# An encoder layer with a 32-expert mixture: TensorE's order in front of the expert loop, row-tiled biases, and 4 MB weight transfers from expert 10 on

### What is the reference?

```python
h = h + mixer(rmsnorm(h, g_mix))                 # ends with  concat(rmsnorm(o_fox), rmsnorm(o_mla)) @ w_o
h = h + cross_attention(rmsnorm(h, g_mem_q), rmsnorm(mem, g_mem_kv), w_mem_q, w_mem_kv, w_mem_o)  # 4 heads of 128
t = rmsnorm(h, g_ffn)
logits = t @ w_router + b_router                 # 32 experts, top 4, softmax over those
y = 0
for e in range(32):
    gu = t @ w_gate_up[e] + b_gate_up[e]         # (1024 x 2048)
    gate = minimum(gu[:, :1024], 7.0)
    up = clip(gu[:, 1024:], -7.0, 7.0)
    act = gate * sigmoid(1.702 * gate) * (up + 1.0)
    y = y + gates[:, e:e + 1] * (act @ w_down[e] + b_down[e])   # w_down[e] is 1024 x 1024
out = rmsnorm(h + y, g_final)
```

### What was edited?

`fills()`, `CROSS` and the orders of TensorE, VectorE and ScalarE in the output projection, the cross attention and the router are changed; two of the `wo` products move into the end of the attention loop. The bias tables are stored as four groups of 32 partitions, and the four bias products of the next expert (gate and up, two column halves each) are issued together at the end of an expert, each over 32 partitions; the wait for the gathered rows moves ahead of them. `y_start` becomes one group of four products over 32 partitions each and moves from expert 0 to expert 1. From expert 10 on every matrix is one transfer of 4 MB (32 KB for each partition) that waits until the whole buffer has been used; expert 31's last up half and its down matrix stay in 1 MB pieces. The core of the diff:

```diff
+HALVES = EARLY + 1
...
-CROSS = [("mq", 0), ("mq", 1), ("cS", 0), ("mq", 2), ("cS", 1), ("mq", 3), ("cS", 2), ("cT", 0), ("cS", 3), ("cT", 1),
-         ("cPV", 0), ("cT", 2), ("out", 0), ("cPV", 1), ("cT", 3), ("out", 1), ("cPV", 2), ("cPV", 3), ("out", 2)]
+CROSS = [("mq", 0), ("mq", 1), ("cS", 0), ("mq", 2), ("cS", 1), ("cT", 0), ("cS", 2), ("mq", 3), ("cPV", 0), ("cT", 1),
+         ("cS", 3), ("cT", 2), ("cPV", 1), ("out", 0), ("cPV", 2), ("cT", 3), ("out", 1), ("cPV", 3), ("out", 2)]
...
+        if q == HEADS + 1:
+            order.append(("wo", 1))
...
+        if q == HEADS:
+            order.append(("wo", 0))
...
-    stage("wo", 6)
-    stage("h1T", 2)
-    order.extend([("wo", 6), ("wo", 7), ("h1T", 2), ("h1T", 3)])
+    order.extend([("wo", 4), ("wo", 2), ("wo", 3), ("h1T", 0), ("wo", 5), ("h1T", 1), ("wo", 6), ("wo", 7), ("h1T", 2),
+                  ("h1T", 3)])
...
-    stage("router", 1)
+    stage("router", 2)
...
+        whole_gate = [slots[:, 0:2 * SLOT], mid[:, 0:2 * SLOT]]
+        whole_up = [slots[:, 2 * SLOT:4 * SLOT], gains_late[:, G_PAD:G_PAD + 2 * SLOT]]
+        whole_down = slots[:, 4 * SLOT:6 * SLOT]
...
-            load("b_down", bdown, dram("b_down", "o e n -> (o e) n"))
             load_down(1, 0)
+            sp.wait_ge(sumsq["h2"], 4)
+            load("b_down", bdown, A["b_down"])
...
-            def between(g, p, e, e_down, up_whole=True):
-
-                gate_pieces(g, p, e)
-                down_pieces(g + 1, e_down)
-                if up_whole:
-                    up_pieces(g, p, e)
-                else:
-                    refill(up_used, g + 1, load_up, 0, p, e)
-
-            with sp.Fori(EARLY, BETWEEN - 1) as pair:
+            def next_gate(g, p, e):
+                sp.wait_ge(gate_full, g + 1)
+                sp.nop(nofuse=True)
+                load_whole(whole_gate[p], w_gu[bass.ds(e, 1), 0], gate_loaded[p][1])
+
+            def next_up(g, p, e):
+                sp.wait_ge(up_full, g + 1)
+                sp.nop(nofuse=True)
+                load_whole(whole_up[p], w_gu[bass.ds(e, 1), 1], up_loaded[p][1])
+
+            def next_down(g, e):
+                sp.wait_ge(down_full, g)
+                sp.nop(nofuse=True)
+                load_whole(whole_down, w_dn[bass.ds(e, 1)], down_loaded[1])
+
+            next_gate(2 * EARLY, 0, 2 * EARLY + 2)
+            down_pieces(2 * EARLY + 1, 2 * EARLY + 1)
+            next_up(2 * EARLY, 0, 2 * EARLY + 2)
+
+            def between(g, p, e, e_down, up_too=True):
+
+                next_gate(g, p, e)
+                next_down(g + 1, e_down)
+                if up_too:
+                    next_up(g, p, e)
+
+            between(2 * EARLY + 1, 1, 2 * EARLY + 3, 2 * EARLY + 2)
+            with sp.Fori(HALVES, BETWEEN - 1) as pair:
                 for p in range(2):
                     g = 2 * pair + p
                     between(g, p, (g + 2) & (E - 1), (g + 1) & (E - 1))
             for g in (2 * BETWEEN - 2, 2 * BETWEEN - 1):
-                between(g, g % 2, g + 2, g + 1, up_whole=g % 2 == 0)
+                between(g, g % 2, g + 2, g + 1, up_too=g % 2 == 0)
             sp.wait_ge(rounds_ready, 1)
             more_pairs = sp.value_load(nit[0:1, 0:1], min_val=E // 2 - 1, max_val=S // SEATS * E // 2 - 1)
 
             with sp.Fori(BETWEEN, more_pairs) as pair:
                 for p in range(2):
                     g = 2 * pair + p
-                    refill(up_full, g, load_up, 1, 1 - p, (g + 1) & (E - 1))
-                    down_pieces(g + 1, (g + 1) & (E - 1))
-                    gate_pieces(g, p, (g + 2) & (E - 1))
-                    refill(up_used, g + 1, load_up, 0, p, (g + 2) & (E - 1))
+                    sp.wait_ge(up_full, g)
+                    sp.nop(nofuse=True)
+                    load_whole(whole_up[1 - p], w_gu[bass.ds((g + 1) & (E - 1), 1), 1], up_loaded[1 - p][1])
+                    next_down(g + 1, (g + 1) & (E - 1))
+                    next_gate(g, p, (g + 2) & (E - 1))
+            refill(up_full, 2 * more_pairs, load_up, 0, 1, E - 1)
             sp.wait_ge(up_full, 2 * more_pairs)
             sp.nop(nofuse=True)
             for i in range(2):
                 sp.dma_start(w_up[1][1][:, 2 * i:2 * i + 2, :].rearrange("p c n -> p (c n)"),
-                             w_gu[E - 1, 1, 1, :, 2 * i * D:(2 * i + 2) * D]).then_inc(last_up[i], 16)
+                             w_gu[E - 1, 1, :, (2 * i + 4) * D:(2 * i + 6) * D]).then_inc(last_up[i], 16)
             for k, used in ((0, down_used), (1, down_full)):
...
+            wo_bank(4)
...
+            wo_bank(2)
+            wo_bank(3)
+            wait_drained(pe, "wo", 2)
+            h1T_part(0)
+            wo_bank(5)
+            wait_drained(pe, "wo", 3)
+            h1T_part(1)
+            wo_bank(6)
+            b = wait_bank(pe, "wo", 7)
+            wo_part(7, range(2), b)
+            wait_drained(pe, "wo", 6)
+            h1T_part(2)
+            wo_part(7, range(2, 4), b).then_inc(fill_sem("wo", 7), 1)
+
+            def mq_part(j, cs, b):
+
+                for c in cs:
+                    mm = nc.tensor.matmul(b[:, 0:S], w_mq[:, c, j * P:(j + 1) * P], aT_v[:, c, :],
+                                          start=(c == 0), stop=(c == DC - 1))
+                return mm
+
+            pe.wait_ge(loaded["w_mq"], 16)
+            b_mq = [wait_bank(pe, "mq", j) for j in range(2)]
+            for t in range(TT):
+                wait_drained(pe, "h1T", 2 * t)
+            mq_part(0, range(3), b_mq[0])
+            wait_drained(pe, "wo", 7)
+            h1T_part(3)
+            mq_part(0, range(3, 4), b_mq[0])
+            mq_part(1, range(4), b_mq[1])
+            for t in range(TT):
+                wait_drained(pe, "h1T", 2 * t + 1)
+            for j in range(2):
+                mq_part(j, range(4, 8), b_mq[j]).then_inc(fill_sem("mq", j), 1)
...
-            route(0, 1).then_inc(routed, 1)
+            route(0, 1).then_inc(fill_sem("router", 0), 1)
             out_part(MEM_HEADS - 1, 3).then_inc(fill_sem("mo", 3), 1)
+            route(1, 0)
             pe.wait_ge(sel_ready, 1)
             b = wait_bank(pe, "rank", 0)
             product("rank", 0, contract(b[:, 0:E], [tri[:, 0, 0:P]], [sel[:, 0, :]]))
-            route(1, 0)
...
-                    mm = nc.tensor.matmul(b[64 * n:64 * n + 64, :], chosen[:, p, 2 * u + n, :], bgu,
+                    r = slice(32 * (2 * u + n), 32 * (2 * u + n) + 32)
+                    mm = nc.tensor.matmul(b[64 * n:64 * n + 64, :], chosen[r, p, :], bgu[r, :],
                                           start=start, stop=False, skip_group_check=True)
                 return mm
+
+            def both_biases(p):
+
+                for n in range(2):
+                    for u, b in enumerate((bank[A_BANK], bank[B_BANK])):
+                        r = slice(32 * (2 * u + n), 32 * (2 * u + n) + 32)
+                        nc.tensor.matmul(b[64 * n:64 * n + 64, :], chosen[r, p, :], bgu[r, :],
+                                         start=True, stop=False, skip_group_check=True)
...
-            def y_start(t):
-
-
-                if t == 0:
-                    pe.wait_ge(loaded["b_down"], 16)
-                for n in range(2):
-                    wait_role(3 + 2 * t + n)
-                    nc.tensor.matmul(bank[Y_BANK[2 * t + n]][:, :], gatesT[:, t * P:(t + 1) * P],
-                                     bdown[0:E, n * 512:(n + 1) * 512], start=True, stop=False, skip_group_check=True)
+            def y_start():
+
+
+                pe.wait_ge(gatesT_ready, 1)
+                pe.wait_ge(loaded["b_down"], 16)
+                for i in range(4):
+                    wait_role(3 + i)
+                for i in range(4):
+                    nc.tensor.matmul(bank[Y_BANK[i]][:, :], gatesT[E * i:E * i + E, :], bdown[E * i:E * i + E, :],
+                                     start=True, stop=False, skip_group_check=True)
 
             def add_residual(t):
...
-            def expert(pair, p, last=False, first=False):
+            def expert(pair, p, last=False, first=False, second=False, whole=True):
 
 
                 g = 2 * pair + p
-                if p == 0 and not first:
-                    pe.wait_ge(xg_ready, 2 * pair + 2)
                 by_pair, by_expert = 16 * pair + 16, 16 * g + 16
+                loaded_by = [gate_loaded[p], up_loaded[p], down_loaded]
+                if whole:
+                    loaded_by = [[s[1]] * 2 for s in loaded_by]
                 if first:
                     first_gate()
                     gate_rows()
                 else:
-                    projection(p, bank_a, w_gate[p], gate_loaded[p], (by_pair, by_pair), gate_used, gate_full)
+                    projection(p, bank_a, w_gate[p], loaded_by[0], (by_pair, by_pair), gate_used, gate_full)
                     pe.wait_ge(res_ready, g)
+                if second:
+                    y_start()
                 if p == 1 and not last:
```

(160 more changed lines are left out.)

89 lines of the change are left out of this document (26 added, 63 removed).

### What does the profiler show before the change?

One profiled execution on the slowest core, in us unless ns is written; L12 is line 12 of the kernel. 1 busy time (PEld: TensorE's weight loads), 2 busy tenths in 40 slices (PEclk: granted clock), 3 DMA queues, 4 the chain that ended last, 5 costly groups with the idle time before them and its releaser, 6 DMA issues.

```text
span 1142.4 us, 13313 instructions
## 1 busy us (share of the span) xinstructions
PE 1103.2 (97%) x5270; PEld 482.7 (42%) x5270; DVE 243.4 (21%) x643; ACT 167.9 (15%) x349; POOL 4.1 (0%) x11
## 2 busy tenths in 40 slices
PE   9999998999999999999999998999999999999997
PEld 5878747634343434343434242434333334242432
DVE  1337523311111111112112121212121212111112
ACT  1315504210110101010101010101010101010102
POOL 0000100000000000000000000000000000000000
PEclk9999999989999999999999999999999999999999
DMA  9455238489999999999999999999999999999996
GB/s 368 175 241 238 77 154 359 161 315 429 427 427 430 429 428 429 430 427 429 429 427 429 429 428 428 429 428 429 429 430 427 430 429 427 429 429 428 429 426 258
DMA packets 33030, 434.01 MB, mean 380 GB/s; under 512 B 3921, under 2 KB 4305, under 8 KB 6897
## 3 DMA queue, kind: packets, MB, share of 16 engines
q1 hardware_dynamic: 32432, 431.63, 89.6%
q10 hardware_dynamic: 576, 2.10, 0.5%
HBM read 432.66 MB, written 1.05 MB: 380 GB/s over the span
## 4 chain that ended last, share of the span: by engine, by line
PE 68%; DMA 27%; DVE 2%; issue 1%; SPq 1%; ACT 1%; DVEq 0%; POOL 0%; ACTq 0%; POOLq 0%
PE bank L846 38%; DMA slots<-in_w_gate_up 18%; PE bank L520 9%; DMA slots<-in_w_down 9%; PE bank L835 3%; PE bank L827 3%; PE bank L859 3%; PE bank L554 2%; PE bank L543 1%; PE bank L509 1%; PE bank L729 1%; PE bank L718 1%; PE bank L949 1%; DVE work L1375 1%; DVE work L1374 1%
## 5 line engine op out<-in xcount | busy, mean ns | idle before, releaser
L846 PE MATMUL bank<-slots,work 128*64 128x512 f32 x2016 | 450.5, 597 | 14.3 <-DMA slots<-in_w_gate_up 7.7
L846 PEld LDWEIGHTS bank<-slots,work 128*64 128x64 f32 x2016 | 140.7, 137 | 307.0 <-issue 271.8
L1363 DVE TENSOR_SCALAR work<-bank 128x512 f32<-128x512 f32 x32 | 22.1, 692 | 504.2 <-PE bank L846 500.6
L846 PE MATMUL bank<-mid,work 128*64 128x512 f32 x512 | 113.9, 594 | 5.1 <-DMA mid<-in_w_gate_up 5.0
L846 PEld LDWEIGHTS bank<-mid,work 128*64 128x64 f32 x512 | 35.8, 137 | 80.5 <-issue 67.9
L859 PE MATMUL bank<-work 64*128 64x512 f32 x256 | 67.9, 628 | 0.7 <-ACT work L1593 0.7
L835 PE MATMUL bank<-work,aug 128*64 128x512 f32 x256 | 66.6, 598 | 0.0
L1374 DVE TENSOR_SCALAR work<-bank 128x512 f32<-128x512 f32 x32 | 22.1, 691 | 202.0 <-PE bank L846 202.0
L827 PE MATMUL bank<-work,hres 128*128 128x128 f32 x480 | 58.5, 275 | 0.0
L846 PE MATMUL bank<-xm,work 128*64 128x512 f32 x256 | 57.9, 592 | 0.0
L846 PE MATMUL bank<-gains_late,work 128*64 128x512 f32 x256 | 57.7, 592 | 0.0
(11 more groups left out here) (210 smaller groups left out, 705.7 us busy)
## 6 DMA issues: line engine op xcount, KB each, us to landing
slots<-in_w_gate_up SPq DMA_DIRECT2D x64, 2048.0 KB, 28.1
slots<-in_w_down SPq DMA_DIRECT2D x62, 2048.0 KB, 21.4
mid<-in_w_gate_up SPq DMA_DIRECT2D x32, 2048.0 KB, 28.0
gains_late<-in_w_gate_up SPq DMA_DIRECT2D x16, 2048.0 KB, 28.7
xm<-in_w_gate_up SPq DMA_DIRECT2D x15, 2048.0 KB, 32.6
slots<-in_w_qk SPq DMA_DIRECT2D x1, 4096.0 KB, 25.7
slots<-in_w_mem_kv SPq DMA_DIRECT2D x1, 4096.0 KB, 14.3
slots<-in_w_o SPq DMA_DIRECT2D x1, 4096.0 KB, 22.3
```

Of the source, the lines that this page charges most:

```text
L846: mm = nc.tensor.matmul(b[64 * n:64 * n + 64, :], lhsT(c), w[c // 4][:, c % 4, n * 512:(n + 1) * 512], start=(first and c == 0), stop=(c = ...
L1363: V.tensor_scalar(zg, bank[A_BANK][:, :], LIMIT, None, ALU.min).then_inc(gate_ready, 1)
```

### How long did it take before?

| what | value |
|---|---|
| time, median of 3 | 1146.34 us (1143.9 to 1148.7) |
| the profiled execution | 1144.19 us |
| its span | 1142.4 us, mean granted clock 0.996 |
| TensorE matmul busy | 1103.2 us (97%) |
| TensorE weight load busy | 482.7 us |
| VectorE, ScalarE, GpSimd busy | 243.4, 167.9, 4.1 us |
| read from HBM | 432.66 MB, 380 GB/s over the span |
| share of the chain that ended last | PE 68%, DMA 27%, DVE 2%, others 3% |
| 2 MB weight transfers, issue to landing | 21.4 us (down) to 32.6 us (up) |

### What happened to the run time?

Faster: a run takes 0.76% less time than it did.

The changed kernel takes 1136.64 us (median of 4, 1135.55 to 1138.61) against 1147.48 us for the kernel before in the same series (1143.9 to 1148.7): ratio 0.9924, 95% interval 0.9903 to 0.9946, that is 8.7 us less with 6.2 to 11.1 us as the interval. The ratio is not the quotient of these two medians of four runs, which lie 10.8 us apart; 22 runs of the kernel before, taken with the first experiments, have a median of 1144.15 us, 7.5 us above the change. The profiled execution took 1136.33 us (before 1144.19), with a span of 1134.5 us (before 1142.4).

A forecast was written before the change was run, and what follows sets the result against it. The prediction took transfers, not TensorE, to bound the kernel from about 260 us on. Start -3.5, holes -4 and tail +1 summed to -6.5 us, so 1139.8 us, range 1132 to 1147.

The forecast's parts named there:

- What bounds the loop: From about 260 us to the end: bound by transfers, not TensorE; each expert brings 12.6 MB, 29.3 us at 429 GB/s.
- The start, -3.5 us: In front of the loop: reordered output projection and cross attention fill most TensorE holes before the first refill, -3.5 us.
- The holes, -4 us: Stream near 250:255, about 3 us lost: moving y_start, as four row groups, and the thinner stretch before it give -4 us.
- The tail, +1 us: After expert 30's up weights: a whole projection instead of half, about +3.5 us, less about 2.5 us of biases: +1 us.
- I expect the same rate: In the loop: whole 4 MB transfers carry the same bytes at the same rate, 429 GB/s.
- The prediction's way to the slower side: 4 MB buffers free late; stream dry 0.5 us between down and gate for each of 22 experts: 1151 us; slower 0.07.

### Why was the prediction right in sum, and where its terms were off?

The prediction was 1139.8 us, 6.5 us below the 1146.34 us of the page before; measured was 1136.64 us, 0.76% faster (interval 0.54 to 0.97%), some 8.7 us. That the sum came so near is in part luck, as the terms below show. The main cause is that the steady stream of expert weights starts 7.5 us earlier, because TensorE hardly idles in front of the loop any more (5.8 of the 7.5 us). With the 4 MB transfers taken back, so that only the order in front of the loop and the biases remained, the kernel took 1133.9 us (ratio 0.9912); with the row-tiled biases and the new y_start alone the ratio was 0.9994, with the 4 MB transfers alone 1.0005. The order in front of the loop was not run quite alone: it is the rest of the first of these against the second, about 9 us (0.0082 x 1144).

**What bounds the loop: right.** TensorE was said to be no bound from 260 us on, although it is busy 97% of the span. With a second, useless group of biases for every expert (some 27 us of TensorE in all) the time stayed at 1136.79 us. Over 800 us of the loop the rate was 428 GB/s with TensorE busy 778 us and with it busy 764 us.

**The start, -3.5 us: the mis-sized term.** It was -7.5 us: expert 0's gate begins at 217.89 us instead of 225.45. The prediction counted the idle time in 180:200 and around the router. These are the waits of TensorE from 120 us to the first refill in the kernel before (line, what it waited for: us in total, times, longest); the full list has 7.9 us, by the windows:

```profile
PE bank L718 <- issue: 1.8, 1, 1.8
PE bank L520 <- ACT xm L1504: 0.9, 1, 0.9
PE bank L509 <- issue: 0.9, 1, 0.9
...
PE bank L643 <- issue: 0.6, 1, 0.6
PE bank L643 <- ACT work L1510: 0.5, 1, 0.5
```

The last four stand in front of 180 us, at the end of the attention loop and at the transposes of the residual stream behind the output projection (h1T), where two output products and the h1T steps have moved; they were left out of the sum. By the windows TensorE idled 3.4 us in 120:180 and 4.5 us from there to the first refill; after the change it is 0.6 and 1.5 us. So the stretch that the prediction did count gave 3.0 us, close to its 3.5. After the change the same list is short:

```profile
PE bank L878 <- DVE work L1370: 1.1, 2, 0.9
PE bank L677 <- issue: 0.6, 1, 0.6
PE bank L554 <- DVE route L1357: 0.3, 1, 0.3
```

Idle time between 120 us and the first refill fell from 7.9 us (109.04 - 101.15) to 2.1 us (101.48 - 99.36), 5.8 of the 7.5 us. The other 1.8 us is less busy time from 120 us on. Of it 0.4 us is that the change is ahead by so much already (the same product starts at 119.43 us instead of 119.81); for the rest the traces do not tell where it went.

**The holes, -4 us: it was -2.7 us, and the larger cause was taken for the smaller.** The first 35 us of the stream moved 344 GB/s before and 377 GB/s after, worth 35 x 33 / 428 = 2.7 us. The prediction named y_start in front of expert 0's down projection and a low clock, and gave the gain to y_start's new place and row tiling. In 249:254 of the kernel before the granted clock was 0.65, which is a mixture of the two levels of 1.2 and 2.4 GHz, and the down projection took 9.51 us instead of 7.02. Its halves are what the next transfers wait for (a window, then a row of the chain: start, us, what):

```profile
249.00:254.00 5.00, 5.00 (x18) 1.51 (x16) 0.00 (x0) 0.00 (x0) 0.00 (x0) 0.65 0.55 236
...
247.52 9.51 PE bank L846 x32
```

With y_start put back in its old place and form behind the new order, the clock stayed full, the stream still moved 380 GB/s and the time rose by only about 1.5 us (ratios 0.9925 and 0.9912, intervals overlapping). So y_start's place alone does not make the hole. Nor does the low clock alone: in the change the down projection was slow too (8.78 us) and the stream moved 377 GB/s. Only the profiled kernels that had both, the kernel before and the kernel before with 4 MB transfers alone, moved 344 and 345 GB/s; the kernel before with the new biases and the new y_start alone, also with a slow down projection (8.78 us), moved 368. Expert 0's down projection ended 28.0 us after the first refill in the kernel before (257.03 and 229.04), 25.0 us after it in the change, 24.9 us with y_start put back, and 23.3 us with neither (the new order with 2 MB transfers throughout). By these the low clock cost expert 0 about 3.0 us (27.99 - 24.94) in the kernel before, and y_start's place and form 1.7 us (24.94 - 23.27); how the 2.7 us of the stream divide between them is not shown.

Ahead of it TensorE had been idle for 1.2 of the 5 us of 220:225 and then fully busy. In the profiled executions all three kernels with the old order in front of the loop (the kernel before, and it with the bias part or the 4 MB transfers alone) had the low stretch near 245 us; of the five with the new order two had it (down projection 8.78 us in the change). Two levels, 1.2 and 2.4 GHz, are also what the Trainium skill has in "TensorE: Matmul & The Clock Gate", section "What's actually happening". What exactly lets the clock fall is left open; no experiment changed it alone.

**The tail, +1 us: right in kind, it was +2.2 us.** TensorE's last projection ended 3.9 us after the last weights before (1132.4 and 1128.5 us) and 6.1 us after them in the change (1123.95 and 1117.8). The projection in the chain, start, us and what, before and then in the change:

```profile
1125.33 7.04 PE bank L846 x32
...
1116.91 7.04 PE bank L928 x32
```

The prediction added about 3.5 us, for a whole up projection after the last long wait instead of half of one, and took off 2.5 us for shorter biases. The first part came out: 7.10 us against 3.68, 3.4 us more. The second was the mis-sized one. From that wait to the last product it is 44.6 us in the change (1079.37 to 1123.95) and 42.1 us before (1090.25 to 1132.37), 2.5 us more, so that the biases and all else gave back only about 1.0 us (3.42 - 2.46). With 2 MB halves and the new biases TensorE waited for weights once more at 1104 us, and the tail was 3.9 us as before: there the biases gave nothing back.

**"I expect the same rate": wrong.** From 400 to 680 us the change moved 431 GB/s and the kernel before 429 (the first 4 MB transfer is issued at 445.6 us); split into two 2 MB transfers each, with all waits kept, it fell to 428 GB/s and the time rose by 4.0 us (ratio 0.9959 against 0.9924, intervals overlapping by a hair). This gain of about 4 us was given back in two places. One is the tail. The other is the drained stream. The prediction's way to the slower side, 0.5 us lost between down and gate in each of 22 experts, did not come; a stretch ran dry once in the change, by another chain: TensorE waited 3.8 us for a whole down matrix near 683 us, the clock fell behind it (0.53 in 685:690), the projection took 9.69 us instead of 7.02, and its buffers came free late.

```profile
685.00:690.00 5.00, 3.10 (x8) 1.01 (x10) 0.00 (x0) 0.00 (x0) 0.00 (x0) 0.53 0.99 426
690.00:695.00 5.00, 5.00 (x20) 1.51 (x18) 0.00 (x0) 0.00 (x0) 0.00 (x0) 0.78 0.85 367
695.00:700.00 5.00, 5.00 (x28) 1.40 (x26) 0.00 (x0) 0.60 (x1) 0.00 (x0) 1.00 0.57 184
```

690:700 moved 275 GB/s, 3.6 us lost (10 x (1 - 275 / 429)). The sum by the traces: -7.5 (start) - 2.7 (first 35 us) - 4 (rate) + 3.6 (drained) + 2.2 (tail) = -8.4 us, beside -7.9 us of the two spans and -8.7 us of the ratio. The errors of single terms, a start twice as large and a missing term for the rate on one side, smaller holes, a drained stream and a longer tail on the other, partly cancelled, and that was luck. With the 4 MB transfers taken back the stream ended at 1118.0 us instead of 1117.8 and the span was 1132.0 us instead of 1134.5, so in these two traces they gained 0.2 us of stream and cost 2.2 us of tail. Whether they cost a little in general (1133.9 us without them, ratio 0.9912 against 0.9924) can't be told, as the intervals overlap.

### What carries over to other kernels?

Where one stream of transfers runs at a constant rate to the end, work out its first refill, its holes and what follows its last byte; a saving on any engine counts only as far as it moves one of these, and 97% busy is no sign of the bound. For the start, add up all idle time of the engine whose work releases the first refill, from the last common point on, and not only the holes that the eye finds. A larger transfer frees and fills a buffer later: look at the waits for it, at the clock behind them and at the tail before its rate is counted as a gain.

### What did the runs show of the hardware?

The rate of loads from HBM followed the size of the transfer even at these sizes: 428 to 429 GB/s with 2 MB (16 KB for each partition), 430 to 432 GB/s with 4 MB (32 KB for each), in stretches of hundreds of us without a dry place. The number of packets fell with it, from 33127 to 23911 between two kernels with the same places in HBM, so that size and packets are not told apart. The stretch 700:1090 of the kernel before, of the change with each transfer split in two, and of the change:

```profile
700.00:1090.00 390.00, 376.38 (x1830) 139.95 (x1826) 64.72 (x148) 38.91 (x61) 0.00 (x0) 1.00 1.01 428
...
700.00:1090.00 390.00, 369.87 (x1822) 144.52 (x1818) 64.08 (x150) 38.69 (x61) 0.00 (x0) 0.99 1.01 429
...
700.00:1090.00 390.00, 374.11 (x1832) 140.81 (x1830) 64.77 (x150) 39.30 (x62) 0.00 (x0) 0.98 1.00 432
```

The Trainium skill has 435 GB/s as the ceiling of the fabric in "DMA: Bandwidth & Descriptors", section "Specifications", and the windows of hundreds of us here stay below it. The same section has about 358 GB/s as HBM's limit for a core, worked out there as a stack's 716 GB/s divided by two cores. This kernel, on one core, read at 428 GB/s for 850 us (264 to 1115 us of the kernel before); no run here has a second core reading beside it, so the share with two is not tested.

Four products over 32 partitions each, in four row groups and two halves of the columns, took 1.02 us together (L918 below), where one pair over 128 partitions had taken 0.86 to 1.01 us and one row-tiled pair by itself, in the change, took 1.00 us (L909). The rows of the change, then of the kernel before, start, us and what:

```profile
225.27 1.00 PE bank L909 x4
...
246.45 1.02 PE bank L918 x8
...
257.03 0.86 PE bank L835 x4
```

The Trainium skill says in "TensorEngine Tiling (Array Packing)", section "Key Properties", that tiles operate independently; the trace agrees, for twice the products in the time of one pair.
